# Expert layer: high and low activations side by side in one 512-column product, made two tiles ahead

## The chip, the cores and the metric

The kernel runs on one NeuronCore of a Trainium2 chip. The metric is the device time of one execution in microseconds (us): the median of three runs before the change is 3705.65 us (3697.76 to 3712.69). The profile comes from one further execution.

## What is computed

The reference is a stack of two transformer blocks of different kinds over 256 tokens of width 1024, each of depth 2. The change touches one part, the expert feed-forward of the first block, which runs in both of its layers:

```python
def peer_ffn(u, wq, keys, u_tab, v_tab):
    ...                                  # choice of 8 x 16 experts and gates for each token
    def blk(args):
        ut, it, gt = args
        ue = u_tab[it]
        h = jax.nn.gelu(jnp.einsum('td,thkd->thk', ut, ue).astype(jnp.float32), approximate=False)
        w = (gt * h).astype(ut.dtype)
        return jnp.einsum('thk,thkd->td', w, v_tab[it])
```

There are 16384 experts with one row of `u_tab` and one of `v_tab` each. The kernel does not gather them. It has a dense table of gates, [expert, token], with zeros where a token did not choose an expert, and takes all experts in 128 tiles of 128: first product, gelu, times gate, second product, summed over the tiles. All products are in float32, each made from three matmuls: every operand is split into a high part (rounded to the matmul's type, by ScalarE) and a low part (the rest, by VectorE), and high x high, high x low and low x high are added.

## The kernel before, around the change

The function is `experts` (lines 1835 to 2057). Of the 128 tiles of a layer, the first 20 (`EARLY`) have their gelu made before, and only their second product is left. The other 108 (`TILES`) go through one body, `step`, which every engine has in its own version. Six steps make a round (`ROUND`), a round is the body of a hardware loop, there are 18 rounds in a layer, and the last one is written out behind the loops. The order on each engine is the order of the code; semaphores alone tie the engines together.

In step h, before the change:

- TensorE: `hidden(h + 1)`, the first products of the next tile: 8 slices of the contraction in two halves of 4, and for each slice three matmuls of 256 columns (`split_matmul`, lines 154 to 156) into a bank of `ps_h`. Then `add_up(h + EARLY)`, the second products of this tile: 12 matmuls of 512 columns into `y`, in two parts c = 0, 1.
- ScalarE (ACT): `up_hi(h + 1)`, the high parts of the next tile's u weights in two halves (128x512 each), each of which waits until TensorE has used the half before it (`u_used`), since there is one buffer for each half; the gelu of tile h from PSUM into `hid` (line 1990); `vp[0].write_hi`, `wp.write_hi`, `vp[1].write_hi`.
- VectorE (DVE): `up_lo(h + 1)`, the low parts of both halves; `wgt = hid * gates` (line 2039); `vp[0].write_lo`, `wp.write_lo`, `vp[1].write_lo`.
- SyncE issues the loads of the v weights (512 KB a tile) and of the u weights two tiles on, each when the low part of the tile that had the place is done.

Into the same steps another job is spread, `SpreadModulation` (lines 186 to 244): in each round one stretch of 512 columns of a matrix-vector product for later layers. In steps 0 to 3 of a round ACT issues a load of 512 KB (`load`) at the head of the step and VectorE does two multiply-adds (`add`, line 234) at the end of it. In step 4 GpSimd sums over the partitions (`sum`, line 240). In step 5 ACT sends the result out (`keep`, line 244) at the end of the step. The first load of the next round has this wait ahead of it, since the sum lies in the memory that it will fill:

```python
        if q == 0:
            sync.wait_ge(self.ready, 1)
            sync.wait_ge(self.added, unit * KD + 1)
            sync.wait_ge(self.stored, unit * 16 + 16)
```

`sync` is ACT here, and `stored` counts landed transfers of `keep`. Layer 0 has this job in all 18 rounds, layer 1 in 17.

Of the kernel before, what the change touches and what calls it, by code (L numbers as in the profile page):

```python
# [9 lines left out]
FR = mybir.dt.float32r  # L10
ACT = mybir.ActivationFunctionType
ALU = mybir.AluOpType
# [3 lines left out]
P = 128  # L16
D = 1024
T = 256
# [126 lines left out]
class SharedParts(Parts):  # L145


    def __init__(self, hi, lo):
        self.hi, self.lo = hi, lo


def split_matmul(pe, out, left, left_at, right, right_at, start, stop, skip=False):

    pe.matmul(out, left.hi[left_at], right.hi[right_at], start=start, stop=False, skip_group_check=skip)  # L154
    pe.matmul(out, left.hi[left_at], right.lo[right_at], start=False, stop=False, skip_group_check=skip)  # L155
    return pe.matmul(out, left.lo[left_at], right.hi[right_at], start=False, stop=stop, skip_group_check=skip)  # L156
# [1678 lines left out]
def experts(nc, name, uP, table, kept, sources, pre_v, y, silu, ada, mods, spread):  # L1835
# [10 lines left out]
    with stage(nc, name) as s:  # L1846
# [15 lines left out]
        def v_users(n, c):  # L1862

            last = n - 2 if n < EARLY - 1 else n - 1
            return 0 if last < 0 else 2 * last + c + 1
        ps_h = s.ps("ps_h", [P, 2, 512])
        work = SpreadModulation(s, Room(kept[:, IN_RING:].rearrange("p n t -> p (n t)")), silu, *ada, mods)
        u_hi, u_split, u_used = s.sem("u_hi"), s.sem("u_split"), s.sem("u_used")
        v_hi, v_split, v_used = s.sem("v_hi"), s.sem("v_split"), s.sem("v_used")
# [17 lines left out]
                h = TILES - ROUND + u  # L1887
                body(h, u, h // RING + 1, ROUNDS - 1, m, first + (count - 1) * SpreadModulation.CW)

        def is_last(h):  # L1890
            return isinstance(h, int) and h == TILES - 1

        with nc.Block() as block:
            @block.sync
# [17 lines left out]
            @block.tensor  # L1912
            def _(pe):
                def hidden(h, u):
                    pe.wait_ge(gelu_done, h + 1)
                    for half in range(2):
                        pe.wait_ge(u_split, h * 2 + (half + 1))
                        for k in range(HK):
                            kk = half * HK + k
                            mm = split_matmul(pe, ps_h[:, u % 2, 0:T], up[half], (ALL, k), uP, (ALL, kk), kk == 0, kk == KD - 1)  # L1920
                        mm.then_inc(u_used, 1)

                def early(n):
                    pe.wait_ge(w_split, n + 1)
                    for c in range(2):
                        hi, lo = v_part(n, c)
                        pe.wait_ge(v_split, n * 2 + (c + 1))
                        for b in range(TB):
                            out, at = y[:, b, c * 512:(c + 1) * 512], (ALL, slice(b * P, (b + 1) * P))
                            pe.matmul(out, wp[n % 2].hi[at], hi, start=n == 0, stop=False, skip_group_check=True)  # L1930
                            pe.matmul(out, wp[n % 2].hi[at], lo, start=False, stop=False, skip_group_check=True)
                            mm = pe.matmul(out, wp[n % 2].lo[at], hi, start=False, stop=False, skip_group_check=True)
                        mm.then_inc(v_used, 1)

                def add_up(n, u, start=False, stop=False):
                    pe.wait_ge(w_split, n + 1)
                    for c in range(2):
                        pe.wait_ge(v_split, n * 2 + (c + 1))
                        for b in range(TB):
                            mm = split_matmul(pe, y[:, b, c * 512:(c + 1) * 512], wp[u % 2], (ALL, slice(b * P, (b + 1) * P)),  # L1940
                                              vp[c], ALL, start, stop, skip=True)
                        mm.then_inc(v_used, 1)

                stay_awake(pe, ps_h[:, 0, 0:T], uP.hi[:, 0, 0:P], uP.hi[:, 0], 10)
                for n in range(EARLY):
                    if n == EARLY - 1:
                        hidden(0, 0)
                    early(n)

                def step(h, u, loads, unit, m, col):  # L1950
                    if not is_last(h):
                        hidden(h + 1, u + 1)
                    add_up(h + EARLY, u, stop=is_last(h))
                rounds(pe, step)

# [8 lines left out]
            @block.scalar  # L1964
            def _(act):
                def up_hi(h, u, loads):
                    act.wait_ge(pre.loaded[u % RING], loads * 16)
                    for half in range(2):
                        act.wait_ge(u_used, h * 2 + (half + 1))
                        up[half].write_hi(act, ALL, pre.tiles[u % RING][0][:, half * HK:(half + 1) * HK]).then_inc(u_hi, 1)  # L1970

                def early(n):
                    act.wait_ge(pre_v.loaded[n % RING], (n // RING + 1) * 16)
                    for c in range(2):
                        act.wait_ge(v_used, 2 + v_users(n, c))
                        act.activation(v_part(n, c)[0], pre_v.tiles[n % RING][0][:, c * 512:(c + 1) * 512], ACT.Copy).then_inc(v_hi, 1)
                        if c == 0:
                            if n >= 2:
                                act.wait_ge(v_used, 2 * n)
                            act.wait_ge(gated, n + 1)  # L1980
                            wp[n % 2].write_hi(act, ALL, wgt[:]).then_inc(w_hi, 1)

                def step(h, u, loads, unit, m, col):
                    if m is not None and u < 4:
                        work.load(act, unit, m, col, u)
                    if not is_last(h):
                        up_hi(h + 1, u + 1, loads + u % RING)
                    act.wait_ge(u_used, h * 2 + 4)
                    act.wait_ge(gated, h + EARLY)
                    act.activation(hid[:], ps_h[:, u % 2, 0:T], ACT.Gelu).then_inc(gelu_done, 1)  # L1990
                    act.wait_ge(pre_v.loaded[u % RING], loads * 16 + EARLY // RING * 16)
                    for c in range(2):
                        act.wait_ge(v_used, h * 2 + (2 * EARLY + c + 1))
                        vp[c].write_hi(act, ALL, pre_v.tiles[u % RING][0][:, c * 512:(c + 1) * 512]).then_inc(v_hi, 1)
                        if c == 0:
                            act.wait_ge(gated, h + (EARLY + 1))
                            wp[u % 2].write_hi(act, ALL, wgt[:]).then_inc(w_hi, 1)
                    if m is not None and u == 5:
                        work.keep(act, unit, m, col)

                act.sem_inc(u_used, 2)
                act.sem_inc(v_used, 2)
                act.sem_inc(gelu_done, 2)
                work.begin_act(act)
                for n in range(EARLY):
                    if n == EARLY - 1:
                        act.wait_ge(v_used, 2 * EARLY - 2)
                        up_hi(0, 0, 1)
                    early(n)
                rounds(act, step)  # L2010
                act.wait_ge(work.stored, units * 16 + 16)

            @block.vector
            def _(dve):
# [17 lines left out]
                            wp[n % 2].write_lo(dve, ALL, wgt[:]).then_inc(w_split, 1)  # L2032

                def step(h, u, loads, unit, m, col):
                    if not is_last(h):
                        up_lo(h + 1, u + 1, loads + u % RING)
                    dve.wait_ge(gelu_done, h + 3)
                    dve.wait_ge(w_split, h + EARLY)
                    dve.tensor_tensor(wgt[:], hid[:], table[:, bass.ds(h + EARLY, 1), :].rearrange("p a t -> p (a t)"),
                                      ALU.mult).then_inc(gated, 1)  # L2040
                    dve.wait_ge(pre_v.loaded[u % RING], loads * 16 + EARLY // RING * 16)
                    for c in range(2):
                        dve.wait_ge(v_hi, h * 2 + (2 * EARLY + c + 1))
                        vp[c].write_lo(dve, ALL, pre_v.tiles[u % RING][0][:, c * 512:(c + 1) * 512]).then_inc(v_split, 1)
                        if c == 0:
                            dve.wait_ge(w_hi, h + (EARLY + 1))
                            wp[u % 2].write_lo(dve, ALL, wgt[:]).then_inc(w_split, 1)
                    if m is not None and u < 4:
                        work.add(dve, unit, m, u)

                for n in range(EARLY):
                    if n == EARLY - 1:
                        up_lo(0, 0, 1)
                    early(n)
                dve.wait_ge(w_split, EARLY)
                work.begin_vector(dve)
                rounds(dve, step)
# [1227 lines left out]
def two_blocks(nc, a, out):  # L3285
# [3 lines left out]
    with ExitStack() as stack:  # L3289
# [3 lines left out]
        g.iota = sb("iota", [P, NKEYS])  # L3293
        g.silu = sb("silu", [P, 2, KD])
        x = sb("x", [P, TB, D])
        uP = Parts(nc, stack, "uP", [P, KD, T])
        summing = ExitStack()
        y = None
        for l in range(DEPTH):
# [161 lines left out]
```

## Time and profile before

| | |
|---|---|
| median of three runs | 3705.65 us |
| profiled execution | 3707.12 us |
| its span, first to last instruction | 3705.4 us |
| mean granted TensorE clock | 0.965 |
| steady tiles of layer 0 | about 757 to 1364 us of the span |
| steady tiles of layer 1 | about 2104 to 2706 us |

Times inside the profile count from the start of the span. The span lies 1.7 us under the time of its own execution, and that time 1.5 us over the median.

### The profile page before, as it was taken

How to read it: one execution, taken by the hardware profiler on the slowest of the kernel's cores; microseconds unless marked ns; L12 is line 12 of the kernel's file. 1: busy time of each engine (PE TensorE's matmuls, PEld its weight loads, DVE VectorE, ACT ScalarE, POOL GpSimd, SP SyncE). 2: the span in 40 equal slices, each digit the busy share in tenths (PEclk: the TensorE clock that was granted, in tenths of full speed). 3: DMA queues.
4: the chain of work that ended last, by engine and by line, in shares of the span. 5: the costliest groups of instructions: out<-in, count | busy, mean ns of one | idle time of the engine just before them, and what ended most of it. 6: DMA issues, size and time to landing. Idle time of an engine off the chain costs nothing. (4 is left out here: it accounts for less than half of the span.)

```text
span 3705.4 us, 60894 instructions
## 1 busy us (share of the span) xinstructions
PE 3416.9 (92%) x19966; PEld 3013.4 (81%) x19966; DVE 2606.5 (70%) x5145; ACT 1772.1 (48%) x3303; POOL 225.4 (6%) x106
## 2 busy tenths in 40 slices
PE   8989899899999978889799999999978799898898
PEld 7877777789998978878687899898967698787797
DVE  4478769778887876576689777787756566445665
ACT  2354327755555544444239555555533354444353
POOL 0011000001011100100000001110102000001000
PEclk9999999999999999999999999999989899899999
DMA  6327432377777765246231677777751244452252
GB/s 232 109 59 285 159 126 80 103 235 251 256 246 240 250 222 160 69 152 235 93 118 35 208 256 240 243 249 253 235 171 64 92 175 166 141 188 87 101 191 107
DMA packets 258417, 637.36 MB, mean 172 GB/s; under 512 B 39144, under 2 KB 70376, under 8 KB 252096
## 3 DMA queue, kind: packets, MB, share of 16 engines
q1 hardware_dynamic: 219700, 560.42, 45.6%
q10 hardware_dynamic: 38540, 74.68, 5.9%
q8 instruction: 99, 1.62, 0.2%
q14 instruction: 78, 0.64, 0.1%
HBM read 633.88 MB, written 1.14 MB: 171 GB/s over the span
## 5 line engine op out<-in xcount | busy, mean ns | idle before, releaser
L154 PE MATMUL experts_ps_h<-uP_hi,experts_u_hi 128*128 128x256 f32 x1728 | 489.5, 283 | 4.0 <-DVE experts_u_lo L142 3.8
L156 PE MATMUL experts_ps_h<-uP_hi,experts_u_lo 128*128 128x256 f32 x1728 | 489.1, 283 | 0.0
L155 PE MATMUL experts_ps_h<-uP_lo,experts_u_hi 128*128 128x256 f32 x1728 | 489.0, 283 | 0.0
L142 DVE TENSOR_TENSOR experts_u_lo<-kept,experts_u_hi 128x512 fp32r<-128x512 f32 x432 | 353.9, 835 | 150.4 <-ACT experts_u_hi L139 138.2
L139 ACT ACTIVATE experts_u_hi<-kept 128x512 fp32r<-128x512 f32 x432 | 268.6, 630 | 346.7 <-PE experts_ps_h L156 275.9
L142 DVE TENSOR_TENSOR experts_v_lo<-u_w,experts_v_hi 128x512 fp32r<-128x512 f32 x432 | 298.4, 691 | 86.3 <-ACT experts_v_hi L139 79.6
L154 PEld LDWEIGHTS experts_ps_h<-uP_hi,experts_u_hi 128*128 128x128 f32 x1728 | 330.7, 191 | 18.3 <-DVE experts_u_lo L142 10.2
L154 PE MATMUL expert_y<-experts_v_hi,experts_w_hi 128*128 128x512 f32 x864 | 339.2, 393 | 1.1 <-DVE experts_w_lo L142 1.1
L155 PE MATMUL expert_y<-experts_v_lo,experts_w_hi 128*128 128x512 f32 x864 | 338.8, 392 | 0.0
L155 PEld LDWEIGHTS experts_ps_h<-uP_lo,experts_u_hi 128*128 128x128 f32 x1728 | 330.8, 191 | 7.7
L139 ACT ACTIVATE experts_v_hi<-u_w 128x512 fp32r<-128x512 f32 x432 | 271.6, 629 | 135.9 <-PE expert_y L156 135.2
L156 PE MATMUL expert_y<-experts_v_hi,experts_w_lo 128*128 128x512 f32 x864 | 336.1, 389 | 0.0
L156 PEld LDWEIGHTS experts_ps_h<-uP_hi,experts_u_lo 128*128 128x128 f32 x1728 | 330.8, 191 | 0.0
L240 POOL PARTITION_ALL_REDUCE kept<-kept x35 | 122.2, 3492 | 1831.9 <-DVE kept L234 1831.9
L234 DVE SCALAR_TENSOR_TENSOR kept<-kept,silu 128x512 f32<-128x512 f32 x280 | 209.8, 749 | 11.0 <-DMA kept<-in_ada_w_all 5.8
L154 PE MATMUL ffn_ps_u<-uP_hi,ffn_up_hi 128*128 128x256 f32 x704 | 201.0, 286 | 5.0 <-DVE ffn_up_lo L142 4.9
L155 PE MATMUL ffn_ps_u<-uP_lo,ffn_up_hi 128*128 128x256 f32 x704 | 200.4, 285 | 0.0
L156 PE MATMUL ffn_ps_u<-uP_hi,ffn_up_lo 128*128 128x256 f32 x704 | 200.4, 285 | 0.0
L156 PEld LDWEIGHTS expert_y<-experts_v_hi,experts_w_lo 128*128 128x128 f32 x864 | 162.3, 188 | 35.3
L154 PEld LDWEIGHTS expert_y<-experts_v_hi,experts_w_hi 128*128 128x128 f32 x864 | 163.1, 189 | 30.2 <-DVE experts_w_lo L142 2.0
L155 PEld LDWEIGHTS expert_y<-experts_v_lo,experts_w_hi 128*128 128x128 f32 x864 | 163.1, 189 | 25.7
L1831 DVE TENSOR_SCALAR choose_col<-iota,slotT 128x128 f32<-128x128 f32 x512 | 163.9, 342 | 6.5 <-PE choose_ps_q L1669 5.9
(630 smaller groups left out, 8154.0 us busy)
## 6 DMA issues: line engine op xcount, KB each, us to landing
u_w<-in_peer_v SPq DMA_DIRECT2D x256, 512.0 KB, 4.4
kept<-in_peer_u SPq DMA_DIRECT2D x216, 512.0 KB
kept<-in_ada_w_all ACTq DMA_DIRECT2D x140, 512.0 KB, 5.3
up_w<-in_ffn_w_up SPq DMA_DIRECT2D x44, 1024.0 KB, 5.6
up_w<-in_od_w_in SPq DMA_DIRECT2D x36, 1024.0 KB, 5.2
in_w<-in_w_in SPq DMA_DIRECT2D x48, 752.0 KB, 4.4
turns<-in_w_gate SPq DMA_DIRECT2D x32, 1024.0 KB, 6.0
down_w<-in_ffn_w_down SPq DMA_DIRECT2D x44, 512.0 KB, 3.4
```

The lines of the kernel that those rows point to most:

```text
L139: return act.activation(self.hi[at], value, ACT.Copy)
L142: return dve.tensor_tensor(self.lo[at], value, self.hi[at].bitcast(F32), ALU.subtract)
L154: pe.matmul(out, left.hi[left_at], right.hi[right_at], start=start, stop=False, skip_group_check=skip)
L155: pe.matmul(out, left.hi[left_at], right.lo[right_at], start=False, stop=False, skip_group_check=skip)
L156: return pe.matmul(out, left.lo[left_at], right.hi[right_at], start=False, stop=stop, skip_group_check=skip)
L234: dve.scalar_tensor_tensor(out=self.acc[:], in0=self.w[:, q % 2, v], scalar=self.silu[:, m // 2, k:k + 1], in1=self.acc[:] if k else self. ...
L240: pool.partition_all_reduce(self.total, self.acc[:], P, REDUCE.add).then_inc(self.summed, 1)
L1831: ins = dve.tensor_scalar(col[:, n % 2, v], g.iota[:], slotT[:, 1, at], slotT[:, 2, at], ALU.is_equal, ALU.mult)
```

## The change

The activations `uP` become one tensor in which the 256 high and the 256 low columns of a slice lie side by side. For a slice of the contraction the first product now has two matmuls: the high weights against all 512 columns, and the low weights against the 256 high ones. One half of a `ps_h` bank then holds the sum with the high activations, the other the sum with the low ones. ACT copies the low half to `hid` (`low_out`), VectorE adds the high half to it (`add`), and ACT makes the gelu in place. The products are made two tiles ahead (`LEAD`) in three banks (`SLOTS`).

```diff
+class SideBySide(SharedParts):
+    def __init__(self, pair):
+        super().__init__(pair[:, :, 0], pair[:, :, 1])
+        self.pair = pair
...
-        ps_h = s.ps("ps_h", [P, 2, 512])
+        SLOTS, LEAD = 3, 2
+        ps_h = s.ps("ps_h", [P, SLOTS, 512])
+        added, low_kept = s.sem("added"), s.sem("low_kept")
...
 # TensorE
                 def hidden(h, u):
-                    pe.wait_ge(gelu_done, h + 1)
+                    pe.wait_ge(added, h + 1)
...
-                            mm = split_matmul(pe, ps_h[:, u % 2, 0:T], up[half], (ALL, k), uP, (ALL, kk), kk == 0, kk == KD - 1)
+                            pe.matmul(ps_h[:, u % SLOTS], up[half].hi[:, k], uP.pair[:, kk].rearrange("p a t -> p (a t)"),
+                                      start=kk == 0, stop=False, skip_group_check=True)
+                            mm = pe.matmul(ps_h[:, u % SLOTS, 0:T], up[half].lo[:, k], uP.hi[:, kk],
+                                           start=False, stop=kk == KD - 1, skip_group_check=True)
...
+                hidden(1, 1)
                 def step(h, u, loads, unit, m, col):
-                    if not is_last(h):
-                        hidden(h + 1, u + 1)
+                    if not is_last(h, LEAD):
+                        hidden(h + LEAD, u + LEAD)
                     add_up(h + EARLY, u, stop=is_last(h))
...
 # ScalarE
+                def low_out(h, u):
+                    act.wait_ge(u_used, h * 2 + 4)
+                    act.wait_ge(gated, h + EARLY)
+                    act.activation(hid[:], ps_h[:, u % SLOTS, T:2 * T], ACT.Copy).then_inc(low_kept, 1)
+                def gelu(h):
+                    act.wait_ge(added, h + SLOTS + 1)
+                    act.activation(hid[:], hid[:], ACT.Gelu).then_inc(gelu_done, 1)
                 def step(h, u, loads, unit, m, col):
                     if m is not None and u < 4:
                         work.load(act, unit, m, col, u)
-                    if not is_last(h):
-                        up_hi(h + 1, u + 1, loads + u % RING)
-                    act.wait_ge(u_used, h * 2 + 4)
-                    act.wait_ge(gated, h + EARLY)
-                    act.activation(hid[:], ps_h[:, u % 2, 0:T], ACT.Gelu).then_inc(gelu_done, 1)
+                    if not is_last(h, LEAD):
+                        up_hi(h + LEAD, u + LEAD, loads + 1)
                     act.wait_ge(pre_v.loaded[u % RING], loads * 16 + EARLY // RING * 16)
                     for c in range(2):
                         act.wait_ge(v_used, h * 2 + (2 * EARLY + c + 1))
                         vp[c].write_hi(...)
                         if c == 0:
                             act.wait_ge(gated, h + (EARLY + 1))
                             wp[u % 2].write_hi(act, ALL, wgt[:]).then_inc(w_hi, 1)
+                            if not is_last(h):
+                                low_out(h + 1, u + 1)
+                    if not is_last(h):
+                        gelu(h + 1)
                     if m is not None and u == 5:
                         work.keep(act, unit, m, col)
...
+                up_hi(1, 1, 1)
+                low_out(0, 0)
+                gelu(0)
...
 # VectorE
                 def step(h, u, loads, unit, m, col):
-                    if not is_last(h):
-                        up_lo(h + 1, u + 1, loads + u % RING)
+                    if not is_last(h, LEAD):
+                        up_lo(h + LEAD, u + LEAD, loads + 1)
                     ...                    # product with the gates, low parts of v and w, as before
+                    if not is_last(h):
+                        add(h + 1, u + 1)
                     if m is not None and u < 4:
                         work.add(dve, unit, m, u)
+                def add(h, u):
+                    dve.wait_ge(low_kept, h + 1)
+                    dve.tensor_tensor(hid[:], ps_h[:, u % SLOTS, 0:T], hid[:], ALU.add).then_inc(added, 1)
...
+                up_lo(1, 1, 1)
+                add(0, 0)
...
-        uP = Parts(nc, stack, "uP", [P, KD, T])
+        uP = SideBySide(stack.enter_context(nc.sbuf_tensor("uP", [P, KD, 2, T], FR)))
```

## Rows read from the trace of the kernel before

**Rows 1.** The head of the page.

```profile
span 3705.4 us, 60894 instructions
```

**Rows 2.** Busy time of each engine by stretch (us), granted clock, DMA share, GB/s.

```profile
core 0: us, PE busy (x) PEld busy (x) DVE busy (x) ACT busy (x) POOL busy (x), PEclk, DMA share, GB/s
757.00:1364.00 607.00, 605.18 (x3875) 550.61 (x3874) 489.05 (x790) 327.57 (x644) 62.85 (x18) 1.00 0.76 247
...
1300.00:1400.00 100.00, 73.45 (x453) 65.53 (x452) 75.72 (x130) 41.30 (x82) 6.99 (x2) 0.88 0.59 198
2000.00:2100.00 100.00, 90.91 (x476) 73.79 (x475) 75.17 (x218) 66.04 (x157) 0.00 (x0) 0.97 0.38 127
2104.00:2706.00 602.00, 599.81 (x3833) 544.68 (x3832) 477.79 (x774) 324.37 (x637) 59.38 (x17) 1.00 0.76 242
```

**Rows 3.** The tile experts_ps_h, whole span: one product line; its waits (us, times).

```profile
L154 PE MATMUL experts_ps_h<-uP_hi,experts_u_hi x1728: 277/283/388, 756.9 to 2705.7; 128*128 128x256 f32 x192
...
  DVE experts_u_lo L142: 14.0, 25
```

**Rows 4.** Timeline of TensorE: first and last products of one step (start, duration).

```profile
1005.48 0.28 PE L154 MATMUL experts_ps_h<-uP_hi,experts_u_hi 128*128 128x256 f32 x1
...
1008.35 0.40 PE L154 MATMUL expert_y<-experts_v_hi,experts_w_hi 128*128 128x512 f32 x1
...
1011.10 0.28 PE L154 MATMUL experts_ps_h<-uP_hi,experts_u_hi 128*128 128x256 f32 x1
```

**Rows 5.** Timeline of ACT around the same step.

```profile
1007.11 0.63 ACT L139 ACTIVATE experts_u_hi<-kept 128x512 fp32r<-128x512 f32 x1 [0.80 <-PE experts_ps_h L156]
...
1011.30 0.63 ACT L139 ACTIVATE experts_v_hi<-u_w 128x512 fp32r<-128x512 f32 x1 [0.42 <-PE expert_y L156]
```

**Rows 6.** Timeline of ACT and its queue from one round to the next.

```profile
1028.16 0.63 ACT L139 ACTIVATE experts_v_hi<-u_w 128x512 fp32r<-128x512 f32 x1 [0.42 <-PE expert_y L156]
1028.29 0.28 ACTq L244 DMA_DIRECT2D modulations<-kept  x1
...
1031.77 1.15 ACT L139 ACTIVATE experts_u_hi<-kept 128x512 fp32r<-128x512 f32 x2 [2.98 <-PE experts_ps_h L156]
...
1034.10 0.42 ACT L139 ACTIVATE experts_w_hi<-experts_wgt 128x256 fp32r<-128x256 f32 x1 [0.39 <-DVE experts_wgt L2039]
...
1034.42 0.61 ACT L139 ACTIVATE experts_v_hi<-u_w 128x512 fp32r<-128x512 f32 x1
```

**Rows 7.** The same place one round later.

```profile
1062.01 0.28 ACTq L244 DMA_DIRECT2D modulations<-kept  x1
...
1065.68 0.63 ACT L139 ACTIVATE experts_u_hi<-kept 128x512 fp32r<-128x512 f32 x1 [3.17 <-PE experts_ps_h L156]
```

**Rows 8.** Timeline of DVE in the first step behind that boundary.

```profile
1032.43 1.29 DVE L142 TENSOR_TENSOR experts_u_lo<-kept,experts_u_hi 128x512 fp32r<-128x512 f32 x2 [2.92 <-ACT experts_u_hi L139]
1033.64 0.42 DVE L2039 TENSOR_TENSOR experts_wgt<-experts_hid,gate_table 128x256 f32<-128x256 f32 x1
...
1035.07 0.69 DVE L142 TENSOR_TENSOR experts_v_lo<-u_w,experts_v_hi 128x512 fp32r<-128x512 f32 x1
1035.68 1.53 DVE L234 SCALAR_TENSOR_TENSOR kept<-kept,silu 128x512 f32<-128x512 f32 x2
```

**Rows 9.** The tile kept, 900 to 1300 us: ns min/median/max; landing of its loads.

```profile
L142 DVE TENSOR_TENSOR experts_u_lo<-kept,experts_u_hi x142: 681/686/2518, 902.0 to 1297.2; 128x512 fp32r<-128x512 f32 x142
...
L240 POOL PARTITION_ALL_REDUCE kept<-kept x12: 3491/3492/3494, 918.8 to 1291.0; - x12
...
DMA to landing us min/median/max: 4.0/5.3/6.5
```

**Rows 10.** Groups by form, whole span: an addend from PSUM, a copy from PSUM.

```profile
L3112 DVE TENSOR_TENSOR ffn_hid<-ffn_si,ffn_ps_u 128x256 f32<-128x256 f32 x44 | 18.5, 421 | 56.9 <-ACT ffn_si L3067 55.3 <-PE ffn_ps_u L156 1.6
...
L3082 ACT ACTIVATE ffn_raw<-ffn_ps_u 128x256 f32<-128x256 f32 x44 | 16.8, 383 | 62.2 <-PE ffn_ps_u L156 62.2
```

More of the change, by code:

```diff
@@ L1888, in rounds, with is_last @@
                 body(h, u, h // RING + 1, ROUNDS - 1, m, first + (count - 1) * SpreadModulation.CW)
-        def is_last(h):
-            return isinstance(h, int) and h == TILES - 1
+        def is_last(h, lead=0):
+            return isinstance(h, int) and h + lead >= TILES - (lead == 0)
         with nc.Block() as block:
@@ L2047, in step @@
                             wp[u % 2].write_lo(dve, ALL, wgt[:]).then_inc(w_split, 1)
+                    if not is_last(h):
+                        add(h + 1, u + 1)
                     if m is not None and u < 4:
                         work.add(dve, unit, m, u)
+                def add(h, u):
+                    dve.wait_ge(low_kept, h + 1)
+                    dve.tensor_tensor(hid[:], ps_h[:, u % SLOTS, 0:T], hid[:], ALU.add).then_inc(added, 1)
+                dve.sem_inc(added, SLOTS)
                 for n in range(EARLY):
```

## The prediction

> **What bounds the kernel now.** I read the head of the page first: the span is 3705.4 us [rows 1], the profiled execution 3707.12 us, the median of the runs 3705.65 us. The sums below are added to 3707; the median lies 1.5 us under it. Then the busy times by stretch: in the steady tiles of the two layers TensorE is busy 605.18 of 607 us and 599.81 of 602 us at a granted clock of 1.00, VectorE 489 and 478, ACT 328 and 324 [rows 2]. So TensorE ends last there, and the waits say the same: over both layers the first products waited 14.0 us for low u weights, in 25 waits [rows 3]. The reader is to see that TensorE has no idle time to give back, only work, and that VectorE is four fifths full.
>
> The timeline of TensorE gives one step: 24 matmuls of 256 columns from 1005.48 to 1008.35 (119.6 ns each), then 12 of 512 columns to 1011.10 (229.2 ns each), 5.62 us in all [rows 4]. From one round to the next (1028.29 to 1062.01) pass 33.72 us [rows 6, 7], six times 5.62.
>
> **What TensorE saves.** The columns stay the same: 256 x 3 a slice before, 512 + 256 after. What goes is the fixed part of one matmul. From the two spacings it is 2 x 119.6 - 229.2 = 10.0 ns; 8 slices x 216 tiles x 10 ns = 17 us. The step becomes 5.62 - 0.08 = 5.54 us, the round 33.2 us. Bounds: 17 us if the spacings hold, nothing if the load of the weights sets the pace of the mixed pair; I take 17. One rule puts it lower: the Trainium skill (TensorE: Matmul & The Clock Gate, Back-to-back issue gap) has N / 2.4 + 2.5 ns for one matmul, so only 2.5 ns go with each one dropped, 4 us in all; the rows show wider spacings than its 109 and 216 ns, and the sum goes by the rows.
>
> **What the others gain in work.** For each tile ACT gets a copy of 256 columns from PSUM and VectorE an addition with one addend in PSUM. Nearest rows: 383 ns and 421 ns [rows 10]. Busy time alone would fit: VectorE has 489 us in 108 tiles, 4.53 us a tile, and 4.95 of 5.54 us is not full. What does not fit is the order.
>
> **The new ring.** In step h after the change: VectorE's `add(h)` lets ACT make `gelu(h)`; ACT passes on to `up_hi(h+2)` only behind that gelu; VectorE's `up_lo(h+2)` follows; then its product with the gates, ACT's `wp.write_hi`, `low_out(h+1)`, `vp[1].write_hi`, VectorE's `vp[1].write_lo`, and `add(h+1)`. That closes a ring of ACT and VectorE once a tile. TensorE is not in it as long as it has finished `hidden(h+1)` when `up_hi(h+2)` comes up, and it started that one about a ring earlier. Before, the gelu stood in front of the v weights and nothing of the same step waited behind it for VectorE.
>
> One turn, by the step behind a round's boundary, where neither engine waited for TensorE [rows 6, 8]:
> - first low u half to gate product 1.21 us (1032.43 to 1033.64); to `wp.write_hi` 0.46 (1034.10); to `vp[1].write_hi` 0.32 (1034.42); to `vp[1].write_lo` 0.65 (1035.07); to the next on VectorE 0.61 (1035.68). Sum 3.25.
> - new between the last two on ACT: `low_out`, 0.32 us like the 256-column copy in front of it (at most 0.38, [rows 10]). So 3.57 from u low part to `add`.
> - `add` itself holds VectorE for 0.34 us: 421 ns less the 0.08 by which its records overlap (1035.07 + 0.69 against 1035.68).
> - two multiply-adds in steps 0 to 3: 1.53 - 0.08 = 1.45.
>
> A turn with multiply-adds is 3.57 + 0.34 + 1.45 = 5.36 us: just under TensorE's 5.54. A turn without them runs over ACT: `add` to gelu 0.46 (as from gate product to `wp.write_hi`), gelu 0.32, `up_hi` to `up_lo` 0.66 (1031.77 to 1032.43), 3.57: 5.01 us.
>
> Two turns of a round are longer. In step 4 GpSimd's sum (3.49 us) stands in VectorE's way: one low u half took 2518 ns where the median is 686 [rows 9]. That is 1.83 us, so 7.19. And at the boundary `keep` now stands behind the gelu, so behind `add`: gelu 0.46 after `add`, `keep` 0.13 after that (1028.16 to 1028.29), then the landing that `stored` waits for, the next loads' issue and `up_hi`, together 3.48 and 3.67 us in the two boundaries shown [rows 6, 7], mean 3.58; then 0.66 and 3.57: 8.40 us.
>
> The round: 3 x 5.36 + 7.19 + 5.01 + 8.40 = 36.7 us. That is above TensorE's 33.2 and above the 33.72 of now, so I expect the ring to be the bound and TensorE to idle 3.5 us a round. The same count for the kernel before (no `low_out`, no `add`, gelu not in the ring; `keep` right behind `vp[1].write_hi`) gives 3 x 4.70 + 6.53 + 3.25 + 6.36 = 30.2 us, under 33.72, as rows 2 demand.
>
> Boundaries with a following load: 17 in layer 0, 16 in layer 1. So (36.7 - 33.72) x 33 = +98 us.
>
> **Loads.** The ACT queue's load for the multiply-adds is now issued behind the gelu, 0.59 us after `add(h)`; the multiply-adds are due 5.36 + 0.34 = 5.70 after it. The load has 5.11 us; landings are 4.0, 5.3, 6.5 us (min, median, max) [rows 9]. At the median it is 0.19 us late, and a step that came late gives the next load that much more, so 0.1 on average: 4 x 33 x 0.1 = +13 us. Bounds: nothing at the minimum, (6.5 - 5.11) / 2 = 0.7, so +92 us, at the maximum. I take the median. SyncE's u load is now issued together with the v load of the step, behind `vp[1].write_lo`, no longer behind the u low part; it has about a turn and 0.8 us (6.1) until `up_hi`. No row shows its landing; I cost it at nothing, because `up_hi` has another 0.3 us of cover in the turns with multiply-adds, and it would cost what it is late beyond that.
>
> **Start and end.** `hidden(2)` now follows `hidden(1)` with no second products between, and waits for one high and one low half (0.66 + 0.69). At the end the last `add`, gelu and product come behind the last `low_out`, some 1.5 us that were covered. Estimate from those rows: 3 us a layer, +6.
>
> Side by side placement of `uP` costs nothing that a row shows: its rows stay contiguous, and the other users write and read the same number of elements. The third bank of `ps_h` takes away the wait of the products for the gelu; none of it shows in the waits, so it gains nothing.
>
> **Sum:** 3707 + 98 + 6 + 13 = 3824 us. The 17 us of TensorE are not in it: TensorE does not bind in this case. Its own range is 3795 to 3860 (landings from the minimum to half a microsecond over the median, 0.38 for `low_out`).
>
> **Rivals.**
> - *The ring stays hidden, TensorE still binds.* Then only its work counts: 3707 - 17 = 3690, or up to 3707 if nothing is saved. For it: rows 2 and 4, and busy time that fits. Against: the ring is 3.5 us longer than TensorE's round. It decides if the boundary's turn is under 8.40 - 3.5 = 4.9 us, that is, if ACT does not stand still for the landing of `keep`; both boundaries of now show that it does [rows 6, 7]. By the Trainium skill's gap named above this case ends near 3703.
> - *Only the late `keep` counts,* the other turns catch up. Then from the start of a product block: `vp[1].write_hi` at 0.20 [rows 4, 5], low part 0.65 on, `add` 0.61 on, `keep` 0.59 on, so at 2.05 where it is at 0.33 now; `up_hi` at 5.63, the low half ready 0.66 + 0.69 later, 6.98, wanted at 5.54. 1.44 us x 33 = 48, less 17, plus 6: 3744 us. For it: the turn with multiply-adds, 5.36, is under 5.54. Against: the turn with GpSimd's sum leaves a lag of over 1 us that the next turn, without multiply-adds, only makes up by 0.5.
> - *Loads bind as well.* u, v and the third load are now issued within a microsecond of each other, and the landings go to the longest of now: +92 in place of 13, 3903 us. For it: the DMA share is 0.76 already [rows 2]. Against: a longer round moves the same bytes more slowly.
>
> That TensorE, idle for a tenth of the round, loses clock is no case of its own: a stretch with 91% busy TensorE still had 0.97, one with 73% had 0.88 [rows 2]; 33.2 us at 0.97 are 34.2, within the ring.
>
> **Chances:** ring 0.58, late `keep` alone 0.15, loads 0.15, hidden 0.12. About 0.5% (19 us) is what a measurement of this kernel can tell from no change. Slower by more 0.88; the hidden case is within 0.5% by its sum and goes past it only if more than 17 us are saved: same 0.08, faster 0.04. The range from 3735 to 3890 holds the first two cases and most of the third, and leaves out the hidden one and the end of the loads.
>
> **What the profile after would show.** Right: TensorE waiting for the low u weights, around 3 us at each boundary; PE busy about 90% in the steady stretch; `keep` to `keep` near 37 us; ACT waiting for VectorE in front of the gelu; two DVE waits of about 0.4 us a tile for `vp[1].write_hi`. Spacing of 229 and 120 ns in the pairs would show the saving per matmul. Wrong: rounds of 33.2 us and PE busy 99% (hidden); a gap only at boundaries, with rounds near 34.6 (late `keep`); VectorE's multiply-adds waiting on the load (loads).

## The result, and the profile after

The changed kernel takes 3866.61 us (median of 4 runs, 3861.53 to 3872.23) against 3703.78 us of the kernel before in the same comparison: ratio 1.0438, 95% interval 1.0412 to 1.0464, 163 us slower. The forecast was 3824 us, slower. Its profiled execution took 3867.64 us, 160.5 more than the profiled one of the kernel before.

The head of the page, and the busy times of the steady stretch of layer 0 (columns as in [rows 2]):

```profile
span 3865.9 us, 58012 instructions
```
```profile
core 0: us, PE busy (x) PEld busy (x) DVE busy (x) ACT busy (x) POOL busy (x), PEclk, DMA share, GB/s
757.00:1400.00 643.00, 590.34 (x2816) 484.42 (x2815) 489.92 (x839) 336.27 (x703) 56.14 (x17) 0.97 0.62 219
```

TensorE was busy all but 2 of 607 us before; now it idles 53 of 643, and its granted clock is 0.97 where it was 1.00. No other engine is near full. The tile `experts_ps_h` says what TensorE waits for (us, times):

```profile
L1930 PE MATMUL experts_ps_h<-uP,experts_u_hi x1728: 387/398/796, 752.3 to 2862.4; 128*128 128x512 f32 x192
L1932 PE MATMUL experts_ps_h<-uP,experts_u_lo x1728: 274/281/418, 752.6 to 2862.6; 128*128 128x256 f32 x192
...
  DVE experts_u_lo L142: 248.5, 147
...
  ACT experts_hid L2004: 235.7, 216
```

The wait for low u weights went from 14.0 us [rows 3] to 248.5, and the gelu (L2004) now waits for VectorE's addition 216 times, once a tile. The maxima of 796 and 418 ns are matmuls at half clock; more of that below.

The boundary between two rounds, on ACT and its queue (compare [rows 6]):

```profile
1024.48 0.62 ACT L139 ACTIVATE experts_v_hi<-u_w 128x512 fp32r<-128x512 f32 x1
1026.19 0.42 ACT L2004 ACTIVATE experts_hid<-experts_hid 128x256 f32<-128x256 f32 x1 [1.09 <-DVE experts_hid L2082]
1026.33 0.28 ACTq L252 DMA_DIRECT2D modulations<-kept  x1
1029.39 0.25 ACTq L228 DMA_DIRECT2D kept<-in_ada_b_all  x1
1029.80 0.40 ACTq L231 DMA_DIRECT2D kept<-in_ada_w_all  x1
1030.43 1.15 ACT L139 ACTIVATE experts_u_hi<-kept 128x512 fp32r<-128x512 f32 x2 [3.82 <-issue]
```

and on VectorE, from the addition before the boundary to the step behind it (compare [rows 8]):

```profile
1025.74 0.42 DVE L2082 TENSOR_TENSOR experts_hid<-experts_ps_h,experts_hid 128x256 f32<-128x256 f32 x1
1031.09 1.29 DVE L142 TENSOR_TENSOR experts_u_lo<-kept,experts_u_hi 128x512 fp32r<-128x512 f32 x2 [4.94 <-ACT experts_u_hi L139]
1032.30 0.42 DVE L2066 TENSOR_TENSOR experts_wgt<-experts_hid,gate_table 128x256 f32<-128x256 f32 x1
1032.64 0.68 DVE L142 TENSOR_TENSOR experts_v_lo<-u_w,experts_v_hi 128x512 fp32r<-128x512 f32 x1
1033.24 0.42 DVE L142 TENSOR_TENSOR experts_w_lo<-experts_wgt,experts_w_hi 128x256 fp32r<-128x256 f32 x1
1034.00 0.69 DVE L142 TENSOR_TENSOR experts_v_lo<-u_w,experts_v_hi 128x512 fp32r<-128x512 f32 x1 [0.34 <-ACT experts_v_hi L139]
1034.61 0.42 DVE L2082 TENSOR_TENSOR experts_hid<-experts_ps_h,experts_hid 128x256 f32<-128x256 f32 x1
1034.94 1.53 DVE L242 SCALAR_TENSOR_TENSOR kept<-kept,silu 128x512 f32<-128x512 f32 x2
1036.39 1.29 DVE L142 TENSOR_TENSOR experts_u_lo<-kept,experts_u_hi 128x512 fp32r<-128x512 f32 x2
```

The reader is to follow the ring here: addition 1025.74, gelu 1026.19, `keep` 1026.33, its landing lets the next loads go at 1029.39, `up_hi` 1030.43, `up_lo` 1031.09, gate product 1032.30, `vp[1].write_lo` 1034.00 behind a wait of 0.34 us for ACT, next addition 1034.61. From addition to addition 8.87 us.

Such turns, from the starts of all L2082 in the timeline, as means over the 17 rounds in front of the last of each layer (us), beside the forecast without loads:

| turn | forecast | layer 0 | layer 1 |
|---|---|---|---|
| across the boundary | 8.40 | 8.73 | 8.83 |
| three with multiply-adds | 5.36 each | 5.81, 5.62, 5.86 | 5.97, 5.60, 5.64 |
| with GpSimd's sum | 7.19 | 7.47 | 7.72 |
| without any | 5.01 | 4.94 | 4.94 |
| round, `keep` to `keep` (16 each) | 36.7 (37.1 with loads) | 38.47 | 38.79 |

From first to last of these additions pass 684.9 and 684.6 us; from first to last gate product of the kernel before 602.4 and 603.9. The two differences add up to 163 us: all of the loss arises between the first and the last tile.

### The profile page after: what moved, and what is told of

Same layout as the page of the kernel before. It is cut to its first block and busy times, and to the rows that moved or that the text cites. A ratio compares the mean times of both kernels' runs of the same rounds, so it can differ in the third digit from the quotient of the medians.

```text
span 3865.9 us, 58012 instructions
## 1 busy us (share of the span) xinstructions
PE 3473.0 (90%) x18238; PEld 2953.1 (76%) x18238; DVE 2678.5 (69%) x5361; ACT 1839.1 (48%) x3519; POOL 224.1 (6%) x106
## 5 line engine op out<-in xcount | busy, mean ns | idle before, releaser
L1930 PE MATMUL experts_ps_h<-uP,experts_u_hi 128*128 128x512 f32 x1728 | 668.4, 423 | 108.3 <-DVE experts_u_lo L142 107.9
L1930 PEld LDWEIGHTS experts_ps_h<-uP,experts_u_hi 128*128 128x128 f32 x1728 | 344.5, 199 | 224.5 <-DVE experts_u_lo L142 140.5
L1932 PE MATMUL experts_ps_h<-uP,experts_u_lo 128*128 128x256 f32 x1728 | 503.6, 291 | 0.0
L1932 PEld LDWEIGHTS experts_ps_h<-uP,experts_u_lo 128*128 128x128 f32 x1728 | 346.3, 200 | 5.1
L139 ACT ACTIVATE experts_u_hi<-kept 128x512 fp32r<-128x512 f32 x432 | 251.5, 623 | 181.9 <-issue 131.1
L242 DVE SCALAR_TENSOR_TENSOR kept<-kept,silu 128x512 f32<-128x512 f32 x280 | 209.7, 749 | 25.4 <-DMA kept<-in_ada_w_all 19.6
L162 PE MATMUL ffn_ps_u<-uP,ffn_up_hi 128*128 128x256 f32 x704 | 201.0, 285 | 5.0 <-DVE ffn_up_lo L142 4.9
L2004 ACT ACTIVATE experts_hid<-experts_hid 128x256 f32<-128x256 f32 x216 | 90.3, 418 | 235.7 <-DVE experts_hid L2082 235.7
L163 PE MATMUL ffn_ps_u<-uP,ffn_up_hi 128*128 128x256 f32 x704 | 200.4, 285 | 0.0
L164 PE MATMUL ffn_ps_u<-uP,ffn_up_lo 128*128 128x256 f32 x704 | 200.3, 285 | 0.0
L139 ACT ACTIVATE experts_w_hi<-experts_wgt 128x256 fp32r<-128x256 f32 x256 | 106.1, 415 | 167.5 <-DVE experts_wgt L2066 161.2
```

Source lines behind the costliest of these rows:

```text
L139: return act.activation(self.hi[at], value, ACT.Copy)
L242: dve.scalar_tensor_tensor(out=self.acc[:], in0=self.w[:, q % 2, v], scalar=self.silu[:, m // 2, k:k + 1], in1=self.acc[:] if k else self. ...
L1930: pe.matmul(ps_h[:, u % SLOTS], up[half].hi[:, k], uP.pair[:, kk].rearrange("p a t -> p (a t)"), start=kk == 0, stop=False, skip_group_che ...
L1932: mm = pe.matmul(ps_h[:, u % SLOTS, 0:T], up[half].lo[:, k], uP.hi[:, kk], start=False, stop=kk == KD - 1, skip_group_check=True)
L2004: act.activation(hid[:], hid[:], ACT.Gelu).then_inc(gelu_done, 1)
```

## Experiments

Each ratio is to the kernel before in runs of its own comparison (3707 to 3709 us; 3704 in that of the changed kernel). Differences to the changed kernel are therefore taken between two comparisons, and are good to some 5 us, by which the kernel before differs between them; where it matters, the difference of the two losses is given beside that of the medians. The first three go against the changed kernel's ring one place at a time; the rest ask for loads, copy, products, the work spread into the ring, and a version whose ring is short enough.

**keep_early.** The result of a round is sent before the last gelu, not behind it.

```diff
+                    if m is not None and u == 5:
+                        work.keep(act, unit, m, col)
                     if not is_last(h):
                         gelu(h + 1)
-                    if m is not None and u == 5:
-                        work.keep(act, unit, m, col)
```

> Ring theory (ACT and VectorE close a ring once a tile, and the landing of keep is in it at each boundary): keep goes out 0.65 + 0.61 + 0.46 = 1.7 us earlier, the boundary's turn falls from 8.8 to about 7.1 us, times 33 boundaries: 57 us off 3867, so about 3810. If the longer landing (3.06 us where it was 2.44) comes only from the u and v loads issued just before keep, another 0.6 us a boundary: 3790. Rival, TensorE bound by slower products: no change, 3867. Rival, late loads alone: no change beyond 10 us.

Measured: 3777.67 us, ratio 1.0192 (1.0176 to 1.0208), 89 us less than the changed kernel (92 by the losses).

```profile
1016.15 0.28 ACTq L252 DMA_DIRECT2D modulations<-kept  x1
1016.35 0.62 ACT L139 ACTIVATE experts_v_hi<-u_w 128x512 fp32r<-128x512 f32 x1
1018.07 0.42 ACT L2004 ACTIVATE experts_hid<-experts_hid 128x256 f32<-128x256 f32 x1 [1.09 <-DVE experts_hid L2082]
1018.75 0.25 ACTq L228 DMA_DIRECT2D kept<-in_ada_b_all  x1
```

`keep` to the next load on ACT's queue is 2.60 us here, 3.06 above, and 2.59 and 3.03 on the mean of all boundaries: it now goes out ahead of the v and u loads. The boundary's turn falls to 6.45 us (2.3 less, 77 us in 33 boundaries), the sum of both parts of the expectation. Of the rest, 7 us are in the first turn behind the boundary (5.67 us where it was 5.89; on the clock there, see below); what the last few are was not found.

**total_apart.** The landing of `keep` leaves the ring.

```diff
-            sync.wait_ge(self.stored, unit * 16 + 16)      # in load
...
+        pool.wait_ge(self.stored, unit * 16 + 16)          # in sum
...
+        work.total = table[:, 0:2].rearrange("p n t -> p (n t)")
```

> The sum over partitions goes to a place of its own, so that the next round's first load no longer waits for the landing of keep; GpSimd waits for it instead, four steps later. Ring theory: the boundary's turn falls from 8.8 to about 6.0 us, 2.8 x 33 = 92 us less: about 3775. If the landing were not in the ring: 3867.

Measured: 3781.35 us, ratio 1.0200 (1.0185 to 1.0216), 85 us less (88 by the losses). The landing is in the ring, but the time came close for another reason than expected: the boundary's turn is 6.78 us and not 6.0, 66 us less in 33 boundaries, since `keep` to the next load still takes 0.9 us on ACT's queue. Another 16 us are in the first turn behind the boundary, 5.40 us where it was 5.89. TensorE's longest gap there is 0.9 us on the mean instead of 3, and the granted clock stays at 1.00, where the changed kernel had 0.97:

```profile
757.00:1400.00 643.00, 612.44 (x2997) 498.45 (x2996) 520.95 (x894) 350.50 (x749) 61.15 (x18) 1.00 0.66 232
```

**gelu_late.** The gelu no longer stands ahead of the next u weights.

```diff
                         up_hi(h + LEAD, u + LEAD, loads + 1)
+                    gelu(h)
...
-                    if not is_last(h):
-                        gelu(h + 1)
...
-                gelu(0)
```

> The gelu is moved behind the next tile's u high parts, so the next u weights no longer wait for add and gelu. Ring theory: turns of 5.4, 5.4, 5.4, 7.2, 3.9 and 6.7 us, a round of 34 us where it is 38.4, so 3867 - 4.4 x 35 = about 3713. Rival, loads bind (u load issued with the v load, late by itself): a round stays above 35.5 us, 3765 or more. Rival, slower products: no change.

Measured: 3747.81 us, ratio 1.0113 (1.0097 to 1.0128): 119 us less, but between the two expectations. The waits from 900 to 1300 us:

```profile
ACT experts_u_hi L139 <- DMA kept<-in_peer_u: 78.1, 38, 2.9
...
PE experts_ps_h L1930 <- DVE experts_u_lo L142: 12.6, 12, 1.9
```

With the gelu out of the ring, ACT comes to the u weights before they have landed.

**u_first** and **gelu_late_u_first.** SyncE's two loads of a step change places, in the changed kernel and in the last one.

```diff
-                    sync.wait_ge(v_split, ...); pre_v.load(...)
                     if not (isinstance(h, int) and h >= TILES - RING):
                         sync.wait_ge(u_split, h * 2 + 2); pre.load(...)
+                    sync.wait_ge(v_split, ...); pre_v.load(...)
```

> The changed kernel with SyncE's two loads of a step in the other order: the u weights first (their place is free earlier), then the v weights. If late loads account for what the round has beyond 37 us (38.4 measured: 0.9 us in the turns with multiply-adds, 0.6 us in the landing of keep), the round falls by about 1 us: 33 us off 3867, about 3834. If the loads cost nothing, as I had put it for the u weights: 3867.

> The gelu behind the next u high parts, and the u loads first. With the gelu late, ACT waited 78 us in 400 for u loads; if these are what kept that kernel at 3748 instead of the 3713 of the ring's sum, this one comes to about 3715. If the ring's turns with GpSimd and at the boundary are the rest, it stays above 3735.

Measured: u_first 3849.43 us (1.0371, 1.0348 to 1.0394), 17 us less than the changed kernel (21 by the losses), some half of what I expected; gelu_late_u_first 3712.04 us (1.0011, 0.9998 to 1.0024), 36 us less than gelu_late, as the ring's sum had it. There ACT's wait for u loads is all but gone:

```profile
ACT experts_u_hi L139 <- DMA kept<-in_peer_u: 0.7, 2, 0.3
```

So the order of the loads costs some 20 us in the changed kernel, and the u loads bind next once the ring is shorter.

**copy_twice.** One more copy of 256 columns on ACT, into a spare tile.

```diff
...
+                    act.wait_ge(spare_done, h + 1)
+                    act.activation(spare[:], ps_h[:, u % SLOTS, T:2 * T], ACT.Copy).then_inc(spare_done, 1)
                     act.activation(hid[:], ps_h[:, u % SLOTS, T:2 * T], ACT.Copy).then_inc(low_kept, 1)
```

> The changed kernel with low_out's copy made twice (the first into a spare tile). ACT has more than 40% idle time in either theory. Ring theory: the copy stands in every turn, 0.27 to 0.32 us x 216 turns = 58 to 69 us more, 3925 to 3936. Rival, only the boundary binds (late keep) and TensorE sets the other turns: the copy counts once a round, 0.3 x 36 = 11 us, about 3878.

Measured: 3917.8 us, ratio 1.0565 (1.0547 to 1.0583), 51 us more than the changed kernel (48 by the losses): 0.24 us a tile from an engine that idles half of its time. That is under the 58 to 69 of the expectation: the turn without other work goes from 4.94 to 5.21, those with multiply-adds rise by 0.1 to 0.2 only. The rival, that only the boundary binds, had 11 us and falls.

**pairs_only.** The kernel before with the products of the change; the sum with the low activations is made and not added (that part of the result is left out).

```diff
-    mm = split_matmul(pe, ps_h[:, u % 2, 0:T], up[half], (ALL, k), uP, (ALL, kk), kk == 0, kk == KD - 1)
+    pe.matmul(ps_h[:, u % 2], up[half].hi[:, k], uP.pair[:, kk].rearrange("p a t -> p (a t)"), ...)
+    mm = pe.matmul(ps_h[:, u % 2, 0:T], up[half].lo[:, k], uP.hi[:, kk], ...)
...
-        uP = Parts(nc, stack, "uP", [P, KD, T])
+        uP = SideBySide(...)
```

> The kernel before with the 512 + 256 column products and nothing else: the gelu reads the half with the high activations, and the sum with the low activations is left out. TensorE binds here, so the time shows what the products save: 17 us by the spacings of 229.2 and 119.6 ns (about 3690), 4 us by the page's gap formula (3700), nothing if the load of weights sets the pace (3704), more than 3704 if the mixed pair runs slower than three products.

Measured: 3692.94 us, ratio 0.9965 (0.9951 to 0.9979), 8 to 18 us less. One step of TensorE:

```profile
1004.45 0.39 PE L1928 MATMUL experts_ps_h<-uP,experts_u_hi 128*128 128x512 f32 x1
1004.67 0.28 PE L1930 MATMUL experts_ps_h<-uP,experts_u_lo 128*128 128x256 f32 x1
...
1007.26 0.40 PE L162 MATMUL expert_y<-experts_v_hi,experts_w_hi 128*128 128x512 f32 x1
...
1010.04 0.39 PE L1928 MATMUL experts_ps_h<-uP,experts_u_hi 128*128 128x512 f32 x1
```

The products take 2.81 us where they took 2.87 [rows 4], the second products 2.78 where they took 2.75: the step is 5.59 us, not 5.54.

**before_unspread** and **after_unspread.** Both kernels without the modulation work in the expert rounds: no loads, multiply-adds, sum or `keep` (left out of the computation; a copy fills the place of its results).

```diff
-    spreads = ([(0, FFN_GATE, 2), (1, 0, 12), (3, 0, 4)], [(2, 0, 12), (3, 2 * D + 1536, 5), (None, 0, 1)])
+    spreads = ([(None, 0, 18)], [(None, 0, 18)])
...                                          # the copy that fills the place
```

> The kernel before without the modulation work in the expert rounds (left out; one copy at the start fills its results from another tensor). TensorE still binds: the round stays at 33.7 us, the time within 15 us of 3707.

> The changed kernel without the modulation work in the expert rounds (left out in the same way). No multiply-adds, no sum on GpSimd, no keep: every turn of the ring is 4.9 to 5.0 us, under TensorE's 5.55, so TensorE binds and this kernel stands within 15 us of the one before without that work. If the ring binds by itself, whatever is spread into it, or if the products are slower, it stays 100 us or more above.

Measured: 3710.77 us (1.0004, 0.9995 to 1.0013) and 3702.7 us (0.9981, 0.9969 to 0.9992). The changed one:

```profile
757.00:1357.00 600.00, 599.96 (x3003) 503.65 (x3002) 403.27 (x752) 366.40 (x750) 0.00 (x0) 1.00 0.54 187
```

With turns of 4.94 us the ring fits under TensorE, TensorE is full, and the change is 8 us faster instead of 163 slower. The loss takes both: the ring, and the work that is spread into it. This pair alone does not part the ring from the loads, since the spread work's loads are gone as well (187 GB/s where it was 219); gelu_late and copy_twice, which leave the loads as they are, do.

**best, best_apart** and **before_apart.** Gelu late, u loads first, and `low_out` behind `vp[1].write_hi`; the same with the place apart; and the place apart in the kernel before.

```diff
                             wp[u % 2].write_hi(act, ALL, wgt[:]).then_inc(w_hi, 1)
-                            if not is_last(h):
-                                low_out(h + 1, u + 1)
                     if not is_last(h):
-                        gelu(h + 1)
+                        low_out(h + 1, u + 1)
...                                          # gelu and loads as in gelu_late_u_first
```

> As the last, and low_out behind the second v high part, where VectorE's low part of it covers the copy. The ring's round by the rows: 3 x 5.0 + 6.9 + 3.6 + 6.4 = 31.9 us, under TensorE's 33.2, so TensorE binds again and the saving of the products shows: 3690 to 3700. If the copy is no part of the ring: the same as the last kernel.

> The last version (gelu late, u loads first, low_out behind the second v high part) with the sum over partitions in a place of its own, so that the landing of keep is out of the ring. If the boundary is what keeps that version at the time of the kernel before (rounds of 33.8 us on average where 33.56 is the shortest), this one loses another 0.25 x 35 = 9 us: about 3700, a little faster than before. If start and end of the stage or the products' spacing are the rest: the same 3708.

> The kernel before with the sum over partitions in a place of its own and nothing else: how much of the last version's gain is the change, how much this place. TensorE's 14 us of waits for low u halves lie mostly at the boundaries, so up to 10 us less: 3698 to 3707. If it comes to 3698 too, the side-by-side products bring nothing measurable; if it stays at 3707, they bring what the last version gains.

Measured: best 3708.62 us (1.0008, 0.9997 to 1.0018), a miss: no gain where 7 to 17 us were expected. TensorE's waits for low u weights were 19.3 us in 40 times over both layers; in best_apart they are fewer:

```profile
  DVE experts_u_lo L142: 5.9, 16
```

best_apart takes 3698.12 us, ratio 0.9973 (0.9960 to 0.9986), and is by its median the fastest complete version here. But before_apart takes 3700.89 us, 0.9982 (0.9971 to 0.9992): the intervals overlap. There TensorE waited for low u weights only once, 0.4 us, where it was 14.0 us in 25 waits. The place apart accounts for most of the gain; what the side-by-side products add to it was not separated from nothing in this pair.

## Why the prediction was right, and where its sizes were off

**The ring.** Right as a mechanism. Taking the gelu out of it (gelu_late) gives 119 us back, shortening or taking out the wait for the landing (keep_early, total_apart) 89 and 85, leaving out all the spread work (after_unspread) all of the loss, and lengthening it by 0.27 us on an engine that is half idle costs 51 us (copy_twice). The turn without extra work was forecast at 5.01 us and is 4.94. Of the signs named, VectorE's wait for `vp[1].write_hi` is there, but once a tile and 0.34 us, not twice and 0.4.

**The size,** 163 us in place of 117. 3867 us lies 7 us past the ring's own range, which ended at 3860; the range on record holds it only because it was drawn wider for the case that loads bind. The terms, and what they measured:

- *The clock.* I held that an idle TensorE loses clock and that this costs nothing, from its busy share. That step failed. TensorE idles 3 us at a boundary, all at once. Before the product at 993.50 us it had been idle since 990.8; the columns behind it are those of [rows 2]:

```profile
993.50 0.80 PE L1930 MATMUL experts_ps_h<-uP,experts_u_hi 128*128 128x512 f32 x1 [2.71 <-DVE experts_u_lo L142]
...
957.00:993.00 36.00, 33.79 (x163) 27.62 (x161) 27.02 (x46) 18.47 (x39) 3.49 (x1) 0.97 0.61 220
993.00:995.00 2.00, 1.50 (x5) 1.30 (x6) 2.00 (x5) 1.34 (x4) 0.00 (x0) 0.51 0.63 237
995.00:997.00 2.00, 2.00 (x9) 1.73 (x9) 1.66 (x4) 0.91 (x3) 0.00 (x0) 0.64 0.00 0
997.00:999.00 2.00, 2.00 (x12) 1.68 (x11) 1.97 (x4) 1.32 (x3) 0.00 (x0) 1.00 0.74 217
```

  The granted clock is at half, the 1.2 GHz level, just when the products start again. Then TensorE is late and comes back into the ring, and ACT waits for it in front of the v weights:

```profile
999.33 0.63 ACT L139 ACTIVATE experts_v_hi<-u_w 128x512 fp32r<-128x512 f32 x1 [0.75 <-PE expert_y L164]
```

  By the clock records of the trace, 25 of 32 whole rounds have such a stretch; in these the first turn behind the boundary is 6.10 us on average, in the other 7 it is 5.30. In each of the 25, ACT waits 0.9 to 1.3 us in all for TensorE in that turn in front of the two halves of the v weights; in none of the 7 does it wait for TensorE there. 0.8 us x 25 = 20 us. In total_apart and keep_early, with gaps of 0.9 and 0.5 us, no whole round has a stretch at half clock, and the first turn is 5.40 and 5.67. No run took the clock alone away, so the price rests on the comparison within one trace.

- *The u loads,* costed at nothing with the remark that no row showed them: 17 to 21 us (u_first; there 29 of 32 rounds have the half clock, so the order of the loads may be worth a little more). Issued behind the v load, they land 4.9 us after their issue, the v loads 3.3, as the list of DMA issues on the page of the changed kernel has it (median over the span, last column):

```profile
u_w<-in_peer_v SPq DMA_DIRECT2D x256, 512.0 KB, 3.3
kept<-in_peer_u SPq DMA_DIRECT2D x216, 512.0 KB, 4.9
```

- *The landing of `keep`,* taken from two boundaries of the kernel before: from `keep` to `up_hi` I had 3.58 us, and over all 33 boundaries it is 4.13 on the mean, 0.55 more. Some two thirds of that is the choice of the two: the kernel before has 3.92 on the mean of its 33. The rest is a longer landing, 3.03 us from issue to the next load where it was 2.83; the v and u loads now go just before it, and with `keep` ahead of them it is 2.59 (keep_early). The boundary's turn is 0.38 us over the forecast, 13 us in 33.
- *GpSimd's sum:* 7.6 us where I had 7.19; the two low u halves take 3.25 us to the gate product as before, 2.04 over their own 1.21, and not the 1.83 by which the longest single one stood out: that one began 0.21 us later behind the sum's start than it does now, and ended at the same time. 14 us with the loads' share.
- *Loads for the multiply-adds* came out as forecast, 13 us: the multiply-adds wait 19.6 us for them over the span, by the page of the profile, where those of the kernel before waited 5.8; 14 us more.
- *Start and end,* 6 us forecast: the loss between first and last addition is already all of the loss, so nothing is seen of it.

The terms overlap (late loads and a late TensorE show in the same turns), so they aren't added up here; the turns are.

**TensorE's saving.** 10 ns a slice were forecast, 17 us. The pair takes 351 ns a slice where three took 359, and the second products around it became 2.5 ns slower each: 0.03 us a tile in the steady step, 6 us, while the whole run gave 8 to 18 (pairs_only) and the comparison without spread work 8. So my 10 ns was near the mark for the pair by itself, 8, and what I left out is the price on its neighbours. The Trainium skill's gap (TensorE: Matmul & The Clock Gate, Back-to-back issue gap), 2.5 ns for a matmul dropped and by that an estimated 4 us in all, lies nearer to the 6 us of the steady step than my 17, though the pair by itself saved 8 ns and not 2.5; its absolute 109 and 216 ns do not agree with the 117 and 235 ns of the pair.

**The rivals.** *Hidden ring* is what after_unspread shows, so without the spread job it would have come true. *Late `keep` alone* falls with copy_twice and gelu_late. *Loads* were a part, not the bound: some 20 us here, 36 us in gelu_late.

## What to carry to other kernels

Count the ring, not the busy time: when an edit makes two engines hand one tile back and forth once more, add up the starts around the whole loop, with what stands in program order between them, and compare the sum over a round with the busy engine's; VectorE at 76% and ACT at 52% were the bound here. A small transfer whose landing is waited for at the head of a step can cost most of its latency in each round as soon as the instruction that issues it stands behind a cross-engine wait: 2.0 of 3.0 us here (total_apart). When a forecast gives the busy engine idle time, ask whether it comes as one gap, and take the clock after such gaps from the trace.

## What the runs showed of the hardware that I had not expected

- Gaps of TensorE near 3 us were followed by half clock in 25 of 32 rounds, and it came just as the products started again (0.51 from 993 to 995 us). The gaps before the other 7 are hardly shorter, 2.93 us on the mean against 3.01. Gaps of 0.9 and 0.5 us (total_apart, keep_early) were followed by none.
- Two 512 KB loads issued 0.6 us apart on one queue: the first lands after 3.3 us, the second after 4.9 on the median; with the u load ahead of the v load by some 2.3 us it lands after 3.5 (900 to 1300 us of u_first).
- Dropping a third of the matmuls of a stream with the same number of columns gave 2% of that stream's time (2.87 to 2.81 us), and the neighbouring stream, unchanged, lost half of it (2.75 to 2.78).
- The low u half that met GpSimd's sum (recorded with 3.49 us) ended 3.04 to 3.08 us after the sum's start in all 69 cases of the two kernels, whether it began 0.53 us after that start (before) or 0.32 (after). By these records it was let go inside the sum and ended 0.4 us ahead of the sum's end.
